# Head sums, norm and rotation of a K or Q panel: tile by tile, or both tiles at once

## The diff under test

Both tiles of a panel are handled as a pair. The second tile's squares are stored with the halves of the partitions exchanged. The head sums of the pair are four products of 64 rows by 64 columns, with ones, each on its own quarter of the array, into banks 4 and 5, and the matrix head_ones is gone. Means, root, reciprocal, norm and rotation are then single instructions over both tiles (the means of K1 stay two); the norm works in place in zs, of which there are now two pairs, while zq and rs have one. The row means move to bank 7, the window sums stand behind the second tile of a chunk, the fold of the next chunk's squares behind the rotation, the root of a pair behind the eviction of the unit that follows the pair, and the last query panel and a memory value panel are loaded ahead of the cached memory values. Counts of semaphores follow.

```diff
@@ -189,6 +189,7 @@
 
 
 KQ = index(("K", "Q"))
+PAIRS = len(KQ) // 2
 EXTRA = index(("VX", "UX"))
 MM = 3
 HEAD_BANK = (3, 4, 6, 7)
...
@@ -269,7 +270,7 @@
         UT = sb("UT", [P, 16, P], scope=s)
         sb("pad_u", [P, 32], scope=s)
         rope = sb("rope", [P, 2, CW], scope=s)
-        zs, zq, kn = (sb(n, [P, 2, ZW], scope=s) for n in ("zs", "zq", "kn"))
+        zs, zq = sb("zs", [P, 2, 2, ZW], scope=s), sb("zq", [P, 2, ZW], scope=s)
         WBR, WBI = sb("WBR", [P, GH, P], scope=s), sb("WBI", [P, GH, P], scope=s)
         sb("pad_w", [P, 16], scope=s)
         ER, EI = sb("ER", [P, GH, P], scope=s), sb("EI", [P, GH, P], scope=s)
...
@@ -409,6 +410,21 @@
 
         t = t[:, 0:n]
         return t.rearrange("p (r a) -> p r a", a=K1_W + 1) if (kind, g) == ("K", 1) else t
+    def pair_of(q):
+        kind, g, _, x, _ = UNITS[KQ[2 * q]]
+        return kind, g, x, K_CHUNKS[g][x] if kind == "K" else ROWS
+    def closes_pair(i):
+        return i in KQ and KQ.index(i) % 2 == 1
+    def both(t, kind, g, n):
+        t = t[:, :, 0:n]
+        return t.rearrange("p c (r a) -> p c r a", a=K1_W + 1) if (kind, g) == ("K", 1) else t
 
     def columns(kind, g, x, by_classes, tail):
 
...
@@ -554,12 +570,14 @@
         sp.wait_ge(kv_st, 16 * 9)
         sp.wait_ge(a_x, 6)
         sp.wait_ge(m_x, 2)
+        n_mv = first_panel("XO") - 1
         weights(MORE_SLOTS_FROM, MORE_SLOTS_FROM + MORE)
         sp.dma_start(CMK[:], I["cache_mem_k"]).then_inc(cm_ld, 16)
+        weights(MORE_SLOTS_FROM + MORE, n_mv + 1)
         sp.dma_start(CMV[:], I["cache_mem_v"]).then_inc(cm_ld, 16)
         sp.dma_start(xmask[:], I["xmask"]).then_inc(cm_ld, 16)
         sp.dma_start(cst[:], I["conv_state"]).then_inc(cst_ld, 16)
-        weights(MORE_SLOTS_FROM + MORE, len(PANELS))
+        weights(n_mv + 1, len(PANELS))
         for n in (KT // 2, KT - 1, KT):
             first = {KT // 2: 0, KT - 1: KT // 2, KT: KT - 1}[n]
             taken(sp, unit_of("DN", n - 1))
...
@@ -729,10 +746,9 @@
 
         def head_root(q):
 
-            kind, g, ct, x, _ = UNITS[KQ[q]]
-            n = K_CHUNKS[g][x] if kind == "K" else ROWS
+            n = pair_of(q)[-1]
             act.wait_ge(z_v, q + 1)
-            nc.scalar.activation(rs[:, q % 2, 0:n], rs[:, q % 2, 0:n], ACT.Sqrt).then_inc(z_rt, 1)
+            nc.scalar.activation(rs[:, :, 0:n], rs[:, :, 0:n], ACT.Sqrt).then_inc(z_rt, 1)
 
         def step_sizes():
 
...
@@ -815,11 +829,16 @@
             act.wait_ge(mm, i + 1)
             if kind in "KQ":
                 n = K_CHUNKS[g][x] if kind == "K" else ROWS
+                if q >= 4:
+                    act.wait_ge(z_T, q // 2 - 1)
                 if q >= 2:
-                    act.wait_ge(z_n, q - 1)
-                    act.wait_ge(z_st, q - 1)
-                nc.scalar.activation(zs[:, q % 2, 0:n], src[:, 0:n], ACT.Copy)
-                nc.scalar.activation(zq[:, q % 2, 0:n], src[:, 0:n], ACT.Square).then_inc(ev_a, 1)
+                    act.wait_ge(z_st, q // 2)
+                nc.scalar.activation(zs[:, q // 2 % 2, q % 2, 0:n], src[:, 0:n], ACT.Copy)
+                if q % 2 == 0:
+                    nc.scalar.activation(zq[:, 0, 0:n], src[:, 0:n], ACT.Square).then_inc(ev_a, 1)
+                else:
+                    nc.scalar.activation(zq[E:P, 1, 0:n], src[0:E, 0:n], ACT.Square)
+                    nc.scalar.activation(zq[0:E, 1, 0:n], src[E:P, 0:n], ACT.Square).then_inc(ev_a, 1)
                 q += 1
             else:
                 n, dst, scale = {"V": lambda: (P, V[:, V_AT[g] + t], (12 + t, 13 if t == CLS else 8 + t, t)[g]),
@@ -840,10 +859,10 @@
                 if kind == "V" and g < 2:
                     act.wait_ge(e_tab, 1)
                 nc.scalar.activation(dst, src, ACT.Copy, scale=RT[:n, scale:scale + 1]).then_inc(ev_a, 1)
-            if i - 1 in KQ and i not in EXTRA:
-                if UNITS[i - 1][:3] == ("K", 2, 0):
-                    token_roots(UNITS[i - 1][3])
-                head_root(KQ.index(i - 1))
+            if UNITS[i][:3] == ("K", 2, 1):
+                token_roots(UNITS[i][3])
+            if closes_pair(i - 1):
+                head_root(KQ.index(i - 1) // 2)
             for step, *y in steps.get(i, ()):
                 step(*y)
 
...
@@ -1099,8 +1118,8 @@
 
         def row_means(c):
 
-            dve.wait_ge(x_st, c + 1)
-            nc.vector.tensor_scalar(e_c[:, CHUNK * c:CHUNK * c + CHUNK], bank[5][:, 0:CHUNK], EPS / D, EPS * EPS, ALU.mult, ALU.add)\
+            dve.wait_ge(rt_rt, c + 1)
+            nc.vector.tensor_scalar(e_c[:, CHUNK * c:CHUNK * c + CHUNK], bank[7][:, P:P + CHUNK], EPS / D, EPS * EPS, ALU.mult, ALU.add)\
                 .then_inc(x_e, 1)
 
         def token_scales(c):
...
@@ -1131,67 +1148,73 @@
                 dve.wait_ge(x_et, 1)
             else:
                 dve.wait_ge(x_e, x + 1 if g == 2 else 4)
-            nc.vector.scalar_tensor_tensor(wide(rs[:, q % 2], kind, g, n), wide(bank[3 + q % 2], kind, g, n), 1.0 / E,
-                                           columns(kind, g, x, e_c[:], e_t[:, EX:EX + TW]), ALU.mult, ALU.add).then_inc(z_v, 1)
+            e = columns(kind, g, x, e_c[:], e_t[:, EX:EX + TW])
+            if kind == "K" and g == 1:
+                for ct in range(2):
+                    ins = nc.vector.scalar_tensor_tensor(wide(rs[:, ct], kind, g, n), wide(bank[4 + ct], kind, g, n), 1.0 / E, e,
+                                                         ALU.mult, ALU.add)
+            else:
+                ins = nc.vector.scalar_tensor_tensor(rs[:, :, 0:n], pair[2].rearrange("p (c n) -> p c n", c=2)[:, :, 0:n], 1.0 / E,
+                                                     e.unsqueeze(1).to_broadcast([P, 2, n]), ALU.mult, ALU.add)
+            ins.then_inc(z_v, 1)
+        def head_norm(q):
+            kind, g, x, n = pair_of(q)
+            z, r = zs[:, q % 2, :, 0:n], rs[:, :, 0:n]
             dve.wait_ge(z_rt, q + 1)
             link(nc.vector.reciprocal(r, r))
-            if q >= 2:
-                dve.wait_ge(z_T, q - 1)
-            nc.vector.scalar_tensor_tensor(kn[:, q % 2, 0:n], zs[:, q % 2, 0:n], col("k_norm" if kind == "K" else "q_norm"), r,
-                                           ALU.mult, ALU.mult).then_inc(z_n, 1)
+            nc.vector.scalar_tensor_tensor(z, z, col("k_norm" if kind == "K" else "q_norm"), r, ALU.mult, ALU.mult).then_inc(z_n, 1)
 
         def rotate(q):
-            kind, g, ct, x, _ = UNITS[KQ[q]]
-            n = K_CHUNKS[g][x] if kind == "K" else ROWS
-            z = kn[:, q % 2, 0:n]
-            zw, tw = (wide(y, kind, g, n) for y in (kn[:, q % 2], tq))
+            kind, g, x, n = pair_of(q)
+            a, b = zs[:, q % 2, :, 0:n], tq[:].rearrange("p (c n) -> p c n", c=2)[:, :, 0:n]
+            aw, bw = (both(y, kind, g, n) for y in (a, b))
             if q == 0:
                 dve.wait_ge(rope_ld, 16)
-            if q == 2:
+            if q == 1:
                 dve.wait_ge(rope_c_ld, 16)
-            if q == 12:
+            if q == 6:
                 dve.wait_ge(rope_t_ld, 16)
                 dve.wait_ge(e_tab, 1)
-            cos, sin = (columns(kind, g, x, rope[:, y], rope_t[:, y]) for y in range(2))
+            cos, sin = (columns(kind, g, x, rope[:, y], rope_t[:, y]).unsqueeze(1).to_broadcast(list(aw.shape)) for y in range(2))
             dve.wait_ge(z_n, q + 1)
             if q:
                 dve.wait_ge(z_T, q)
-            link(nc.vector.stream_shuffle(tq[:, 0:n], z, PARTNERS))
-            nc.vector.tensor_tensor(tw, tw, sin, ALU.mult)
-            link(nc.vector.tensor_tensor(zw, zw, cos, ALU.mult))
-            a, b = z, tq[:, 0:n]
+            link(nc.vector.stream_shuffle(b, a, PARTNERS))
+            nc.vector.tensor_tensor(bw, bw, sin, ALU.mult)
+            link(nc.vector.tensor_tensor(aw, aw, cos, ALU.mult))
             if kind == "Q":
 
-                dst = QT[:, 2 * g + ct]
+                dst = QT[:, 2 * g:2 * g + 2]
                 ends = [slice(0, HALO), slice(HALO + OWN, ROWS)]
                 for y in ends:
-                    nc.vector.tensor_tensor(dst[:, y], a[:, y], b[:, y], ALU.add)
-                dst, a, b = (y[:, HALO:HALO + OWN] for y in (dst, a, b))
-                dst = dst.rearrange("p (r i) -> p i r", r=CLS)
-                a, b = (y.rearrange("p (i r) -> p i r", r=CLS) for y in (a, b))
+                    nc.vector.tensor_tensor(dst[:, :, y], a[:, :, y], b[:, :, y], ALU.add)
+                dst, a, b = (y[:, :, HALO:HALO + OWN] for y in (dst, a, b))
+                dst = dst.rearrange("p c (r i) -> p c i r", r=CLS)
+                a, b = (y.rearrange("p c (i r) -> p c i r", r=CLS) for y in (a, b))
             elif g == 0:
-                nc.vector.tensor_tensor(KE[:, g, ct, 2:4], a[:, 0:2], b[:, 0:2], ALU.add)
-                nc.vector.tensor_tensor(KE[:, g, ct, 4:EX], a[:, n - DT:n], b[:, n - DT:n], ALU.add)
-                dst, a, b = KT0[:, ct], a[:, 0:n - DT], b[:, 0:n - DT]
```

(140 more changed lines are left out.)

## What the kernel has to compute

```python
z = xn @ p['w_in']                      # 1024 -> q | k | v | u
q = rope_partial(rmsnorm(q, p['q_norm']), pos) * (HEAD_DIM ** -0.5)
k = rope_partial(rmsnorm(k, p['k_norm']), pos)
# three head groups of 4 heads: (window, dilation) = (128,1), (512,4), (2048,16)
o, lse = dilated_attn(q, k, v, window, dil)       # per group
y, h_re, h_im = s5_scan(u, ...)                   # beside it: state space model
mixed = concat(rmsnorm(attn), rmsnorm(gated y)) @ p['w_out']
h = x + mixed
h = h + cross_attention(rmsnorm(h), memory keys and values)
out = h + conv_ffn(rmsnorm(h))
```

## Baseline

| | |
|---|---|
| median of 3 runs | 465.26 us (462.13 to 465.72) |
| profiled execution | 464.12 us, span 462.3 us (slowest core; the cores take 456.1 to 462.3) |
| TensorE matmuls (PE) busy | 450.8 us, 98% of the span |
| TensorE weight loads (PEld) busy | 396.0 us, 86% |
| VectorE (DVE) busy | 277.3 us, 60% |
| ScalarE (ACT) busy | 156.5 us, 34% |
| GpSimd (POOL) busy | 53.9 us, 12% |
| mean transfer rate | 181 GB/s |
| TensorE clock granted | 9 tenths or more of full speed in 39 of 40 slices |

### Profiler output for the unedited kernel

One profiled execution on the slowest core, in us unless ns is written; L12 is line 12 of the kernel. 1 busy time (PEld: TensorE's weight loads), 2 busy tenths in 40 slices (PEclk: granted clock), 3 DMA queues, 4 the chain that ended last, 5 costly groups with the idle time before them and its releaser, 6 DMA issues.

```text
span 462.3 us, 9126 instructions; the slowest of 8 cores (456.1 to 462.3 us)
## 1 busy us (share of the span) xinstructions
PE 450.8 (98%) x3570; PEld 396.0 (86%) x3570; DVE 277.3 (60%) x893; ACT 156.5 (34%) x387; POOL 53.9 (12%) x122
## 2 busy tenths in 40 slices
PE   7898999998999999999999999999999999999997
PEld 6787888885677678888778889888999999999997
DVE  1357596989988993854747234372367777774000
ACT  2155916114412152437173541244134333331000
POOL 0000049652110019000000000000000000000000
PEclk9999999999999999999899999999999999999999
DMA  7996000200433148949623339998488888855870
GB/s 182 273 316 224 1 0 2 89 2 2 133 141 115 40 155 117 209 173 299 220 92 103 139 103 306 337 337 322 155 281 294 282 275 287 285 190 168 286 265 25
DMA packets 18890, 83.52 MB, mean 181 GB/s; under 512 B 3244, under 2 KB 6428, under 8 KB 11776
## 3 DMA queue, kind: packets, MB, share of 16 engines
q1 hardware_dynamic: 17024, 81.04, 53.8%
q0 software_dynamic: 1536, 1.78, 2.6%
q10 hardware_dynamic: 288, 0.12, 0.1%
HBM read 80.61 MB, written 1.72 MB: 178 GB/s over the span
## 4 chain that ended last, share of the span: by engine, by line
PE 68%; DVE 12%; ACT 8%; DMA 7%; issue 2%; SPq 2%; DVEq 0%; ACTq 0%
PE pair L1738 52%; DMA W<-in_w_xq 5%; PE pair L1691 3%; DMA W<-in_w_in 3%; ACT XW L705 2%; DVE rs L1137 2%; DVE sq L1096 2%; ACT sq L700 1%; PE pair L1785 1%; DVE t L1073 1%; PE pair L2161 1%; PE pair L1829 1%; PE pair L2133 1%; DVE rs L1134 1%; DVE tq L1160 1%
## 5 line engine op out<-in xcount | busy, mean ns | idle before, releaser
L1738 PE MATMUL pair<-XW,W 128*128 128x258 f32 (+4 forms) x448 | 101.0, 378 | 3.2 <-DMA W<-in_w_in 2.8
L1738 PE MATMUL pair<-W,XW 128*128 128x256 f32 x432 | 98.4, 381 | 0.0
L1738 PE MATMUL pair<-XB,W 128*128 128x134 f32 x832 | 96.5, 277 | 1.0 <-DMA W<-in_w_xq 1.0
L1738 PEld LDWEIGHTS pair<-XB,W 128*128 128x128 f32 x832 | 95.8, 189 | 1.2 <-DMA W<-in_w_xq 1.2
L1738 PEld LDWEIGHTS pair<-XW,W 128*128 128x128 f32 x448 | 78.9, 194 | 19.9 <-issue 6.5
L1738 PEld LDWEIGHTS pair<-W,XW 128*128 128x128 f32 x432 | 81.0, 190 | 12.6 <-issue 1.8
L1738 PE MATMUL pair<-A,W 128*128 128x134 f32 x352 | 40.5, 277 | 0.0
L1738 PEld LDWEIGHTS pair<-A,W 128*128 128x128 f32 x352 | 40.4, 189 | 0.0
L1059 ACT ACTIVATE cv<-UB,cols 128x134 f32<-128x134 f32 x44 | 21.7, 498 | 52.2 <-DVE UB L1615 43.3
L1137 DVE RECIPROCAL rs<-rs 128x258 f32<-128x258 f32 (+3 forms) x20 | 32.4, 1619 | 11.2 <-ACT rs L735 11.2
L1738 PE MATMUL pair<-XA,W 128*128 128x134 f32 x256 | 29.8, 277 | 0.0
(11 more groups left out here) (367 smaller groups left out, 569.7 us busy)
## 6 DMA issues: line engine op xcount, KB each, us to landing
W<-in_w_up SPq DMA_DIRECT2D x22, 1024.0 KB, 5.5
W<-in_w_down SPq DMA_DIRECT2D x16, 704.0 KB, 5.6
W<-in_w_in SPq DMA_DIRECT2D x8, 1024.0 KB, 4.9
W<-in_w_xkv SPq DMA_DIRECT2D x8, 1024.0 KB, 14.9
W<-in_w_out SPq DMA_DIRECT2D x4, 1024.0 KB, 5.3
W<-in_w_xq SPq DMA_DIRECT2D x4, 1024.0 KB, 13.1
W<-in_w_xo SPq DMA_DIRECT2D x4, 1024.0 KB, 21.5
stage<-in_xc SPq DMA_DIRECT2D x3, 1032.0 KB, 17.1
```

The source lines that it names most:

```text
L1738: ins = nc.tensor.matmul(out, *pairs[k], start=k == (6 if early else 0), stop=k == (5 if early else len(pairs) - 1))
```

## Timing with the edit

Faster: a run takes 1.3% less time than it did.

| | before | after |
|---|---|---|
| median time | 465.72 us (10 runs) | 459.56 us (10 runs) |
| ratio, with its 95% interval | | 0.9867 (0.9836 to 0.9898) |
| profiled execution, span | 462.3 us | 456.9 us |
| TensorE matmuls busy | 450.8 us | 448.3 us |
| VectorE busy, instructions | 277.3 us, 893 | 270.2 us, 803 |

The change makes the kernel 1.3% faster, 6.2 us. In some runs the cores of one die had a lower granted clock and took longer (485.27 us, for example); they count in the medians, while the ratios leave them out, and of the last kernel under Experiments there were no others.

What follows compares the result with a forecast made beforehand. The prediction took TensorE, busy 98% of the span, as the bound. It summed 465.3 - 4.7 (head sums) - 3.5 (waits) + 4 (given back) to about 461 us, predicting 461.0 us, range 454.5 to 467.

Steps and rivals of the forecast that it cites:

- TensorE bounds the kernel, so only its work and its waits count: Whole kernel: TensorE is busy 98% of the span, so only TensorE work or TensorE waits count.
- Head sums on quarters of the array save 4.7 us: K and Q head sums, 9.4 us on the chain: a pair on quarters costs one present sum, saving 4.7 us.
- Waits worth 3.5 us: TensorE's waits for folded squares (1.8 us), pieces (1.4 us) and query panel (1.0 us): 3.5 us counted as saved.
- Given back 4 us, as pairing serialises norm and rotation: From 116 to 160 us: K0 head sums wait 2 to 3 us for VectorE, impulse products 1 to 2 us.
- The half microsecond that the last pair might cost at the transposes after the memory keys: After the memory keys: the final pair may hold the transposes by half a microsecond.
- VectorE's shorter instruction list is worth nothing by itself: VectorE's merged instructions: fewer of them gain no time unless TensorE's work or waits shrink.
- way to slower that the prediction named: State scans and their store some 5 us later, TensorE waiting at three places, 12 us in all: 469 us; slower 0.10.
- The gain reaches the end: Behind the change: transfers are released by the kernel's own progress, so the gain should last to the end.

Runs made afterwards that it cites:

- the last kernel under Experiments: The changed kernel with window sums behind a chunk's first K tile and the fold ahead of the rotation again; runs of 480.8 to 487.42 us, no comparable time.

## Afterwards

### Why the prediction held its range, and which of its terms did not

The main cause: the change takes away TensorE's waits for ScalarE, VectorE and one weight load, about 4.0 us on the median core. The new order of the work removes them: the kernel before with three of the new orders, still tile by tile, took 461.76 us (ratio 0.9918, 3.8 us of the 6.2). VectorE's instructions over both tiles at once are what keeps new and larger waits from coming with the pairs: with VectorE alone put back to tile by tile the kernel took 469.81 us. TensorE's own shorter work is the lesser part, 1.4 us. The prediction said 461.0 us, 454.5 to 467; measured were 459.56 us, 6.2 us less than before where 4.3 were forecast. That it came so near is in part luck: a saving that was 3.3 us too large and a loss of 4 us that did not come nearly cancel.

**TensorE bounds the kernel, so only its work and its waits count: right.** It is 98% busy in both kernels.

**Head sums on quarters of the array save 4.7 us: three times too much.** Quarters do overlap: four products of 258 columns on distinct quarters take 0.60 us, and on the same two quarters 1.02 us. But with two full products per pair put back alone, the impulse products came only 1.4 us later, and the kernel took 460.43 us. Two errors: 0.55 us was taken for every K sum, and it is that of 324 columns, while a sum of 258 columns takes 0.43 to 0.44; and a pair on quarters takes 0.60 us rather than one sum's time, with 0.20 us more in the full products behind it (17.52 against 17.32 us for 80 records). Of 0.27 us per pair, 0.07 are left.

**Waits worth 3.5 us: right in kind, larger.** All went: 1.8 us for the folded squares, 1.4 for the pieces, 0.5 on the median core for the query panel (1.0 to 1.3 on four cores), and 0.3 for a V tile that the prediction left out, 4.0 us together. The reason given for the first, window sums one unit later, was too narrow: with them back behind the first tile, the fold ahead of the rotation, and pairing kept, six of eight cores had no such wait. With the three orders alone, without pairing, the old waits went too, but 1.4 us for V tiles and 1.1 us for the squares of K0 came, and the stretch up to the cross outputs shortened on the median core by 1.9 us instead of 7.25.

**Given back 4 us, as pairing serialises norm and rotation: this did not happen.** From 116 to 160 us TensorE is busy 43.96 of 44 us. The head sums of K0 begin at 138.66 us, as ScalarE's last square, begun at 138.22, is done: the danger was real, the sum of it was not. The prediction's working does not allow for the first pair of K1 being handed to VectorE early: its head sums begin at 113.7 us, where the second K1 tile's began at 120.0 us before. That this is the reason is read from the traces; no run moved it. The half microsecond that the last pair might cost at the transposes after the memory keys did not come either: TensorE has no wait there.

**VectorE's shorter instruction list is worth nothing by itself: the step that failed.** With means, reciprocal, norm and rotation put back to one instruction per tile, all else kept, the kernel took 469.81 us, 10 us more, and was 0.71% slower than the kernel before. VectorE's busy time rises by 8.2 us, from 270.2 to 278.4. TensorE waits 0.9 us for the squares of K0, and the last part of the Toeplitz matrix's store falls behind the next weight panels: on the six of eight cores where it does, TensorE waits 3.3 to 5.9 us for it, and after the longest wait it runs at a granted clock of 0.50 for 5.5 us; the other two cores wait 0.3 us at most. With the merged instructions the last part is issued 1.2 to 2.4 us ahead of the panels on all eight cores, and none waits. This is the kind of way to slower that the prediction named, a late store, and not its size: it had the store some 5 us later and 469 us, but after the first window sums the store starts 5.2 us earlier in the changed kernel than before, and still 1.7 us earlier tile by tile, where TensorE and with it the panels are 4.5 us earlier. That 469 us was measured there is chance.

**The gain reaches the end: right.** From the first window sums on, on the median core, it is 6.1 us at the impulse products, 6.35 us at the minor scores and 7.25 us from the cross scores on, behind the load that was moved forward. The time shows 6.2 us, as the start differs: in the profiled executions the median core reaches its first window sums at 22.25 us before and 23.7 us after.

The sum of the 7.25 us, by these readings: 4.0 us of waits, 1.4 us of quarters, and about 1.9 us that is left over. Part of it is fewer interruptions of the dense products: a chunk (the stretch from one window sums to the next) with two groups of small products in place of three takes 22.53 us instead of 22.63, on core 1 of the kernel with full paired sums and of the one with the three orders alone. The rest is not explained.

### What to carry to other kernels

An engine with idle time that stands in a chain with the bound engine is not free: count how far ahead of its consumer each handoff is done, and what transfer starts right after it, before a longer chain is called harmless. Removing waits by order alone can move part of them to the next engine: here 2.2 us of new waits for ScalarE came for about 4 us removed. For small products on parts of the array, count the full products before and after them too.

### What the runs showed of the hardware

Two 64x64 products on the same quarter, one after the other, can be dearer than full products of the same columns: in this kernel the four of a pair (258 columns) took 1.02 us on two quarters, 0.60 us on four, and its two full products 0.87 us. After 5.9 us without work TensorE ran for 5.5 us at a granted clock of 0.50, so 16 records of 134 columns took 3.87 us, and 2.02 us later; the wait cost about half of itself again. A store in eight parts whose last one was issued 0.7 us behind the first of three weight loads of 1 MB took 8.0 to 10.7 us for its slowest part to land, on six cores; issued 0.3 us or more ahead of them, on the other two and on all cores of the changed kernel, 5.3 to 6.8 us.
